# Expert choice from 112 candidate pairs in place of 256, with 36 z blocks ahead of it in place of 40

## What was changed

For two sorted lists the pair of ranks (i, j), counted from 0, can be among the best 16 sums only where (i+1)(j+1) is at most 16. So the candidates become the first four ranks with all sixteen partners and the other twelve ranks with the first four: 4 x 16 + 12 x 4 = 112. The sums are built by two operations in place of one; the place in the list is turned back into two ranks by two more shifts and masks and three more small operations. The number of z blocks ahead of the choice is 36 in place of 40, and the order of the buffers in the v stage follows from it.

```diff
-FIRST_Z = 40
+FIRST_Z = 36
+WIDE, NARROW = 4, 4
+PAIRS = WIDE * 16 + (16 - WIDE) * NARROW
...
-            m = V.did(ve.tensor_tensor(cand, top_v[:, t, :, 0, :].unsqueeze(3).broadcast_to([P, PH, PTOP, PTOP]),
-                                       top_v[:, t, :, 1, :].unsqueeze(2).broadcast_to([P, PH, PTOP, PTOP]), ALU.add))
+            for at, lo, hi, n in ((0, 0, WIDE, PTOP), (WIDE * PTOP, WIDE, PTOP, NARROW)):
+                m = V.did(ve.tensor_tensor(cand[:, :, at:at + (hi - lo) * n].rearrange("p h (i j) -> p h i j", j=n),
+                                           top_v[:, t, :, 0, lo:hi].unsqueeze(3).broadcast_to([P, PH, hi - lo, n]),
+                                           top_v[:, t, :, 1, 0:n].unsqueeze(2).broadcast_to([P, PH, hi - lo, n]), ALU.add))
             for h in range(PH):
-                m = top16(cand[:, h].rearrange("p i j -> p (i j)"), cand2[:, h % 2, :], best[:, h, :], best_i[:, h, :], [m])
+                m = top16(cand[:, h, :], cand2[:, h % 2, :], best[:, h, :], best_i[:, h, :], [m])
             V.need(m)
-            V.did(ve.tensor_scalar(rank_u[:, 0], best_i, 4, None, ALU.logical_shift_right))
-            m = V.did(ve.tensor_scalar(rank_u[:, 1], best_i, 15, None, ALU.bitwise_and))
+            V.did(ve.tensor_scalar(bits_u[:, 0], best_i, 4, None, ALU.logical_shift_right))
+            V.did(ve.tensor_scalar(bits_u[:, 1], best_i, 2, None, ALU.logical_shift_right))
+            V.did(ve.tensor_scalar(bits_u[:, 2], best_i, 15, None, ALU.bitwise_and))
+            m = V.did(ve.tensor_scalar(bits_u[:, 3], best_i, 12, None, ALU.bitwise_and))
             V.need(m)
-            m = V.did(ve.tensor_copy(rank, rank_u))
+            m = V.did(ve.tensor_copy(bits, bits_u))
+            V.need(m)
+            m = V.did(ve.scalar_tensor_tensor(out=rank[:, 0], in0=bits[:, 1], scalar=float(WIDE * PTOP // NARROW - WIDE),
+                                              in1=bits[:, 0], op0=ALU.subtract, op1=ALU.max))
+            V.need(m)
+            m = V.did(ve.scalar_tensor_tensor(out=bits[:, 3], in0=rank[:, 0], scalar=float(WIDE), in1=bits[:, 3],
+                                              op0=ALU.is_ge, op1=ALU.mult))
+            V.need(m)
+            m = V.did(ve.tensor_tensor(rank[:, 1], bits[:, 2], bits[:, 3], ALU.subtract))
...
-    V_ORDER = (3, 1, 2, 0)
+    V_ORDER = (3, 2, 0, 1)
```

More of the change, by code:

```diff
@@ L1810, in build @@
         top_i = carve([P, NT, PH, 2, PTOP], s3, U32)
-        cand, eq = (qsT[:, 8 * x:8 * x + 8, :].rearrange("p (h) (i j) -> p h i j", j=PTOP) for x in range(2))
-        cand2 = carve([P, 2, PTOP * PTOP], s3)
+        eq = qsT[:, 8:16, :].rearrange("p (h) (i j) -> p h i j", j=PTOP)
+        room = qsT[:, 0:8, :].rearrange("p h n -> p (h n)")
+        cand = room[:, 0:PH * PAIRS].rearrange("p (h n) -> p h n", h=PH)
+        bits_u, bits = (room[:, at:at + 4 * P].rearrange("p (i h k) -> p i h k", i=4, h=PH) for at in (PH * PAIRS, PH * PAIRS + 4 * P))
+        bits_u = bits_u.bitcast(U32)
+        cand2 = carve([P, 2, PAIRS], s3)
         best = carve([P, PH, PTOP], s3)
         best_i = carve([P, PH, PTOP], s3, U32)
-        rank_u = carve([P, 2, PH, PTOP], s3, U32)
         rank = carve([P, 2, PH, PTOP], s3)
```

## The computation

```python
v1, i1 = lax.top_k(s1, 16)                  # sorted, best first
v2, i2 = lax.top_k(s2, 16)
cand = (v1[..., :, None] + v2[..., None, :]).reshape(chunk, heads, 256)
vs, ci = lax.top_k(cand, 16)
e1 = take_along_axis(i1, ci // 16)
e2 = take_along_axis(i2, ci % 16)
idx = e1 * 128 + e2
g = softmax(vs)
z = einsum('td,thkd->thk', xc, u_experts[idx])
a = gelu(z) * g
out = einsum('thk,thkd->td', a, v_experts[idx])
```

## Where the time went without the edit

| what | value |
|---|---|
| median of 3 runs | 1343.13 us (1341.51 to 1344.74) |
| span of the profiled execution | 1340.0 us |
| TensorE busy | 1266.5 us (95%) |
| VectorE busy | 1063.1 us (79%) |
| ScalarE busy | 597.1 us (45%) |
| GpSimd busy | 252.1 us (19%) |
| granted TensorE clock, 480 to 1080 us | 1.00 in every stretch of 40 us |
| TensorE, VectorE, GpSimd busy, 640 to 680 us | 37.64, 38.87, 39.07 of 40 us |
| the same, 720 to 760 us | 40.00, 33.43, 0.00 of 40 us |

### Its profile

How to read it: one execution, slowest core, us unless ns; L and a number is a source line. 1 busy time by engine, 2 the same in 40 slices (tenths; PEclk the granted TensorE clock), 3 DMA queues, 4 the chain that set the end, 5 groups by cost and what they waited for, 6 DMA issues and landing times.

```text
span 1340.0 us, 21959 instructions
## 1 busy us (share of the span) xinstructions
PE 1266.5 (95%) x8283; PEld 1098.2 (82%) x8283; DVE 1063.1 (79%) x2318; ACT 597.1 (45%) x1105; POOL 252.1 (19%) x180
## 2 busy tenths in 40 slices
PE   5988899988999899999989999999999999999997
PEld 5577865676697569999979999999988888888886
DVE  5587896787677688999998888899977777777776
ACT  1434683536243525565544444444443433333332
POOL 0354000460000005699950000000000000000001
PEclk9999999999999999999999999999999999999999
DMA  9877632857578335454434444444465555555553
GB/s 355 288 236 265 239 131 64 299 211 260 188 276 303 110 134 213 158 196 164 172 127 158 146 154 149 151 158 144 156 214 194 190 196 196 189 195 197 189 194 105
DMA packets 92382, 256.82 MB, mean 192 GB/s; under 512 B 9472, under 2 KB 16896, under 8 KB 91904
## 3 DMA queue, kind: packets, MB, share of 16 engines
q1 hardware_dynamic: 59728, 195.91, 41.9%
q10 hardware_dynamic: 32560, 59.66, 12.4%
HBM read 254.47 MB, written 1.06 MB: 191 GB/s over the span
## 4 chain that ended last, share of the span: by engine, by line
PE 57%; DVE 26%; DMA 5%; POOL 4%; issue 4%; ACT 3%; SPq 1%; ACTq 0%; DVEq 0%; POOLq 0%
PE bank L1736 25%; PE bank L1729 17%; PE bank L2008 4%; PE bank L1123 3%; DVE arena L434 2%; PE bank L693 2%; DVE arena L970 2%; DMA arena<-in_w_in 2%; POOL head_ms L824 2%; DVE arena L1833 1%; DVE arena L1828 1%; DMA arena<-in_nsa_w_in 1%; DVE u_lo L685 1%; DVE arena L1933 1%; DVE v_lo L685 1%
## 5 line engine op out<-in xcount | busy, mean ns | idle before, releaser
L1729 PE MATMUL bank<-h_hi,u_hi 128*128 128x256 f32 x632 | 180.8, 286 | 5.1 <-POOL u_lo L1768 4.0
L1729 PE MATMUL bank<-h_lo,u_hi 128*128 128x256 f32 x632 | 176.4, 279 | 0.0
L1729 PE MATMUL bank<-h_hi,u_lo 128*128 128x256 f32 x632 | 176.4, 279 | 0.0
L1729 PEld LDWEIGHTS bank<-h_hi,u_hi 128*128 128x128 f32 x632 | 119.0, 188 | 6.5 <-POOL u_lo L1768 2.8
L2165 POOL TENSOR_SCALAR raw<-raw 128x1024 f32<-128x1024 f32 x1 | 3.4, 3435 | 627.2 <-DMA raw<-in_final_g 627.2
L1729 PEld LDWEIGHTS bank<-h_hi,u_lo 128*128 128x128 f32 x632 | 119.5, 189 | 0.0
L1729 PEld LDWEIGHTS bank<-h_lo,u_hi 128*128 128x128 f32 x632 | 119.3, 189 | 0.0
L2104 ACT ACTIVATE u_hi<-raw 128x1024 fp32r<-128x1024 f32 x64 | 68.0, 1062 | 104.3 <-PE bank L1736 104.3
L2104 ACT ACTIVATE v_hi<-raw 128x1024 fp32r<-128x1024 f32 x64 | 68.0, 1062 | 101.1 <-PE bank L1736 101.1
L1729 PE MATMUL bank<-h_hi,v_hi 128*128 128x256 f32 x392 | 111.3, 284 | 0.9 <-POOL v_lo L1768 0.9
L1729 PE MATMUL bank<-h_lo,v_hi 128*128 128x256 f32 x392 | 109.2, 279 | 0.0
(11 more groups left out here) (275 smaller groups left out, 3471.3 us busy)
## 6 DMA issues: line engine op xcount, KB each, us to landing
raw<-in_u SPq DMA_DIRECT2D x128, 512.0 KB, 3.5
raw<-in_v SPq DMA_DIRECT2D x128, 512.0 KB, 3.5
arena<-in_ada_t SPq DMA_DIRECT2D x80, 512.0 KB, 4.9
arena<-in_ada_w SPq DMA_DIRECT2D x12, 512.0 KB, 12.1
raw<-in_nsa_w_in ACTq DMA_DIRECT2D x3, 2048.0 KB, 12.0
arena<-in_moba_w_in ACTq DMA_DIRECT2D x3, 2048.0 KB, 14.9
arena<-in_w_in ACTq DMA_DIRECT2D x3, 2048.0 KB, 10.2
arena<-in_w_query ACTq DMA_DIRECT2D x3, 2048.0 KB, 10.9
```

What stands on the lines that cost most here:

```text
L1729: last = pe.matmul(zbank[k].t[:, 0:S], u[:, c, :], h[:, c, :], start=n == 0, stop=n == 3 * DC - 1)
```

## A guess before measuring

VectorE's expert choice was taken to end last, ahead of the gate products. About 10 us saved, against 11.3 us of moved z blocks and 3 to 6 of waits, with about 4 back: near 2 us lost, 1344.8 us (1340.5 to 1350).

## Measured

Run time stayed within half a per cent, up by 0.50%.

The changed kernel takes 1350.08 us (median of 4 runs, 1348.36 to 1351.88), the kernel before beside it 1343.53 us (4 runs, 1341.51 to 1344.74). The ratio is 1.0050, with a 95% interval of 1.0031 to 1.0069: slower, by some 6.7 us.

The account below looks back on a forecast made before the run.

Parts of the forecast that it names:

- VectorE ends last, so the end moves by what the choice gets shorter, less the moved blocks: Stretch before the gate products: VectorE's expert choice outlasts TensorE's z blocks; four moved blocks cost 11.3 us.
- The scans save 12 us: Expert choice on VectorE: 80 list scans, narrowed from 256 to 112 elements, save 0.15 us each, 12 us.
- The candidate sums save 1 us: Expert choice on VectorE: the candidate sum shrinks from 2,048 to 896 elements, saving about 1 us.
- The added operations cost 3 us, and 3 to 6 us of waits: VectorE's added shifts, masks, larger conversion and small operations: some 3 us undisturbed, plus 3 to 6 us waiting for GpSimd.
- GpSimd's earlier end gives back about 4 us: Second token tile: GpSimd splits four blocks fewer before the choice ends, so last operations may run uncontended, about 4 us back.
- The way to 1350 us: nearly every added operation waits and nothing comes back: Strongest slower case: added VectorE operations wait for GpSimd, choice shortens only 4 us, end 1350 us; chance of slower 0.37.

## Review

### Why the prediction was wrong

The prediction was 1344.8 us, no change, with a range of 1340.5 to 1350; the kernel took 1350.08 us, 0.5% more (interval 0.31% to 0.69%), just beyond the upper end. The main cause of the loss: four z blocks of 2.83 us each, 11.3 us, moved behind the expert choice, and the choice did not get shorter to match. It got only 3.3 us of 96.8 shorter, because the added shifts and masks on VectorE wait for GpSimd's operations: they and what follows them up to the ranks took 18.6 us in place of 1.6, which ate the 12.0 us that the shorter scans saved; GpSimd's earlier end gave 8.3 us back. In a run in which GpSimd made only 64 of the 1,024 columns of each low part (0.32 us an operation in place of 2.4 when nothing disturbs it), the same unchanged VectorE program took 62.0 us for the choice in place of 93.5, its shifts 0.21 to 0.35 us in place of 2.42, and the kernel 0.9913 of the time before. With the 112 pairs alone and the old 40 blocks the kernel took 1.0005 (0.9987 to 1.0023) of the time before: the pairs brought nothing. With the 36 blocks alone it took 1.0032 (1.0018 to 1.0046).

- *VectorE ends last, so the end moves by what the choice gets shorter, less the moved blocks.* Right. TensorE's wait for the choice grew from 1.2 to 13.0 us, and the first gate product came 4.2 us earlier counted from the start of the choice, against 11.3 us of moved blocks: 7.1 us lost, by the runs 6.7. Behind that product the kernel took 657.0 us in place of 646.4, so the moved blocks cost 10.6 us there, near the 11.3 taken for them. TensorE can't use its wait: it had 38 z blocks done, two of the four lead blocks among them, and the transposes of the choice stand in its program ahead of the other two.
- *The scans save 12 us.* Right to the tenth: 37.99 to 26.00 us.
- *The candidate sums save 1 us.* They saved 0.1. In the first tile they went from 2.32 to 1.20 us; in the second, beside a busy GpSimd, the one operation of before took 4.42 us and the two of after 5.48.
- *The added operations cost 3 us, and 3 to 6 us of waits.* This is the step that failed, in size: they cost 17.0 us. The 3 us were right: with GpSimd out of the way the places took 4.5 us to become ranks in both tiles, against 1.6 before. The waits came to 14.1 us in place of 3 to 6. The mechanism was named, an operation waits for GpSimd's to end, but 3 to 6 us is two or three such waits of 2 us, and there were six whole ones. They don't come singly: a short operation that has waited ends just after GpSimd has begun its next one (603.51 us against 603.38), so the next short operation waits for nearly the whole of that. Three of the four shifts of each tile took 2.42 to 2.44 us one after the other, in step with GpSimd. It needn't be so each time: with the pairs alone and 40 blocks one shift slipped through in 0.22 us. The trace before was misleading too, by luck: both pairs of shifts had come where GpSimd paused, and showed 0.21 to 0.34 us.
- *GpSimd's earlier end gives back about 4 us.* Right in kind and larger: 8.3 us net (some 10.5 in the second tile, less 2.2 lost in the first, where one more product waited), with its last low part for the kept blocks done at 663.4 in place of 679.9 us. It also goes some way to explain why the 36 blocks alone cost less than 11.3 us: the choice with the old 256 pairs then took 93.2 us, as short as with the new pairs.
- *The way to 1350 us: nearly every added operation waits and nothing comes back.* The time came out so, but by other sums, and that is luck. The choice shortened by 3.3 us, near the 4 of this case. The waits fell on the shifts, not on the three small operations behind them, which ran in GpSimd's pauses or after its end at 0.29 to 0.30 us; and 8.3 us did come back.

The Trainium skill's page "SBUF — State Buffer" (section "SBUF: two separate sides") says that VectorE and GpSimd share one pair of ports as an exclusive lock: whichever starts first holds it for its whole instruction, and the other blocks fully. The trace agrees for the shifts (2.42 us beside GpSimd, 0.21 to 0.35 us without it). The page says it of VectorE's operations with two inputs from SBUF or in a two-port mode; the shifts have one input, and no row here shows in which mode they ran.

What stays open: removing the two added shifts and the three small operations per tile brought the kernel back to 1.0000 (0.9983 to 1.0017) of the time before, but shortened the choice by 3.3 us only in the profiled execution, since the conversion (2.39 us in place of 0.43) and two equality products (4.38 and 4.37 us in place of 2.29) waited in their stead. The profile accounts for 3.4 us of the difference between this kernel and the changed one, which is some 6.7 us by the ratios and 4.5 by the medians (1350.08 and 1345.60 us); the intervals just leave room for 3.4, and single executions differ in where the waits fall.

### What to carry to other kernels

Where GpSimd works beside VectorE, count VectorE's operations of the kinds that the trace shows waiting (here shifts, conversions and products), not their elements: each short one can cost a whole GpSimd operation, and several in a row can lock into its rhythm. Price an added operation by the worst neighbour of its kind in the trace, not by an instance that happened to fall into a pause. And before work is moved out from beside a chain, check that the chain has really become shorter, with that change alone.

### What the runs showed of the hardware that was not expected

- One shift of 128 x 128 integers took 6.96 us: it waited through three GpSimd operations back to back and ended with the last. Most others waited for the end of one. What decides this isn't shown.
- Not every VectorE operation waits. The searches and replacements of the top 16 (lists of 112) took 0.26 to 0.28 us each beside a busy GpSimd, and the sum over 2,048 elements took 2.29 us in every instance, with GpSimd busy or not, while products of the same size took 4.3 to 4.4 us where they had to wait for it and 2.29 us alone.
- GpSimd waits too. In the changed kernel two of its operations took 4.8 us beside the shifts (from 598.67 and from 603.38 us) and 6.8 us beside the equality products (from 609.55 us); cut to 64 columns, one took 1.92 us beside a product in place of 0.32.
- TensorE's granted clock fell in the 13 us wait, by stretches of 5 us (kernel after; busy us and count of TensorE, granted clock, DMA share, GB/s):

```profile
665.00:670.00 5.00, 2.66 (x24) 1.00 0.21 79
670.00:675.00 5.00, 0.00 (x0) 0.58 0.00 0
675.00:680.00 5.00, 0.00 (x0) 0.50 0.00 0
680.00:685.00 5.00, 4.37 (x21) 0.55 0.01 2
685.00:690.00 5.00, 5.00 (x45) 1.00 0.59 189
```

It is 0.50 (1.2 of 2.4 GHz) until after the work has begun again, so the three z blocks after the wait took 9.48 us in place of 3 x 2.83 = 8.49, and the six transposes 1.79 us against two times 0.55 before. The clock therefore cost at most 1.7 us of the loss.
